# Alternating 512-column and 256-column products within a slab of the feature-major projections

### What does this kernel compute?

```python
def first_block(x, ...):
    h = rmsnorm(x, g_pre_mix[l])
    proj = jnp.einsum('bsd,de->bse', h, w_in[l]) + b_in[l]      # 2048 -> 9216
    ...                                                         # attention, convolution, gates
    y = jnp.einsum('bsd,de->bse', merged, w_o[l])
    x = x + rmsnorm(y, g_post_mix[l])
    h = rmsnorm(x, g_pre_mlp[l])
    f = jnp.square(jax.nn.relu(jnp.einsum('bsd,df->bsf', h, w_up[l])))
    f = jnp.einsum('bsf,fd->bsd', f, w_down[l])
    return x + rmsnorm(f, g_post_mlp[l])

def second_block(x, mem, ...):
    p = rmsnorm_2(h, mix_norm_w[l]) @ w_in[l]
    ...                                                         # delta rule, RWKV-7
    h = h + jnp.concatenate([o_dn, o_rw], axis=-1) @ w_out[l]
    h = h + memory_cross_attention(...)
    h = h + squared_relu_mlp(rmsnorm_2(h, ffn_norm_w[l]), ffn_w1[l], ffn_w2[l])
    return rmsnorm_2(h, final_norm_w)
```

### What was edited?

Slabs of two weight tiles outside the special cases (the token-major ones, those that take the two parts of x one after the other, and the one that starts with some products done) go through a new function. It has three steps: the first tile's four 512-column products; then, after the wait for `lo`, the second tile's 512-column products, each followed by the first tile's 256-column product of the same k; then the second tile's four 256-column products. The products, their operands and the signal at the end of the slab are the same.

```diff
+        def half_slab_behind(pe, g, par, j, slot, s):
+
+
+            for t in range(3):
+                if t == 1:
+                    pe.wait_ge(lo_ready, s + 1 + RING)
+                for k in range(KG):
+                    x = g.x[:, g.x_from + j * KG + k]
+                    if t < 2:
+                        nc.tensor.matmul(pg[:, par, t, :], lhsT=hi[:, slot, k, t * P:(t + 1) * P], rhs=x,
+                                         start=(j == 0 and k == 0), stop=False)
+                    if t:
+                        ins = nc.tensor.matmul(pg[:, par, t - 1, 0:T], lhsT=lo[:, slot, k, (t - 1) * P:t * P], rhs=x[:, 0:T],
+                                               start=False, stop=(j == g.groups - 1 and k == KG - 1))
+            ins.then_inc(slab_used, 1)
+
         def gemm_pe(pe, g, after=None, x_tiles=None, of=None, each=None, begun=0):
@@ -504,6 +520,11 @@
                             continue
                         nc.tensor.matmul(pg[:, par, t, :], lhsT=hi[:, slot, k, t * P:(t + 1) * P], rhs=g.x[:, k, :],
                                          start=False, stop=False)
+                    if not (k0 or single or g.tiles == 1):
+                        half_slab_behind(pe, g, par, j, slot, s)
+                        if each:
+                            each()
+                        continue
                     for t in range(0 if k0 else g.tiles):
                         c = t * P
                         for k in range(KG):
```

### Where does the old version spend its time?

How to read it: one execution, slowest core, us unless ns; L and a number is a source line. 1 busy time by engine, 2 the same in 40 slices (tenths; PEclk the granted TensorE clock), 3 DMA queues, 4 the chain that set the end, 5 groups by cost and what they waited for, 6 DMA issues and landing times.

```text
span 2824.8 us, 48248 instructions
## 1 busy us (share of the span) xinstructions
PE 2775.9 (98%) x18618; PEld 2405.2 (85%) x18618; DVE 1936.3 (69%) x2354; ACT 1411.8 (50%) x1807; POOL 116.7 (4%) x130
## 2 busy tenths in 40 slices
PE   9999999999999999999999999999999999999998
PEld 8888888888888888888887888788888888888886
DVE  7898887768646556465787676955877556565564
ACT  6545557566434444344666446544654344343444
POOL 0000000150000000000000000131200000000000
PEclk9999999999999999999999999999999999999999
DMA  7555545766566665666464444402546666666664
GB/s 244 184 180 177 172 157 165 234 188 199 187 194 189 191 193 186 195 190 191 140 208 138 131 121 121 141 4 77 186 157 192 193 190 190 192 189 192 189 191 151
DMA packets 415244, 487.92 MB, mean 173 GB/s; under 512 B 14960, under 2 KB 346736, under 8 KB 415072
## 3 DMA queue, kind: packets, MB, share of 16 engines
q1 hardware_dynamic: 413216, 478.55, 54.5%
q0 software_dynamic: 1856, 6.98, 0.7%
HBM read 482.33 MB, written 3.15 MB: 172 GB/s over the span
## 4 chain that ended last, share of the span: by engine, by line
PE 88%; DVE 6%; ACT 3%; issue 2%; DMA 1%; ACTq 0%; DVEq 0%; SPq 0%
PE pg L514 36%; PE pg L521 19%; PE pg L465 16%; PE pg L470 8%; DVE lo L370 2%; PE p L1214 1%; PE pg L476 1%; DVE work L924 1%; ACT hi L329 1%; PE p L1231 1%; PE p L1664 0%; DVE xa L782 0%; PE pg L1939 0%; DVE dnc L1331 0%; DVE work L902 0%
## 5 line engine op out<-in xcount | busy, mean ns | idle before, releaser
L370 DVE TENSOR_TENSOR lo<-raw,hi 128x1024 fp32r<-128x1024 f32 x895 | 1082.5, 1228 | 687.8 <-ACT hi L329 684.2
L329 ACT ACTIVATE hi<-raw 128x1024 fp32r<-128x1024 f32 (+1 forms) x894 | 935.6, 1056 | 1119.0 <-PE pg L521 658.3
L514 PE MATMUL pg<-xa,hi 128*128 128x512 f32 x4144 | 1049.1, 395 | 2.4 <-DVE work L417 1.1
L514 PEld LDWEIGHTS pg<-xa,hi 128*128 128x128 f32 x4144 | 746.5, 189 | 141.1 <-issue 1.8
L521 PEld LDWEIGHTS pg<-xa,lo 128*128 128x128 f32 x4208 | 572.9, 190 | 50.1 <-DVE lo L370 10.1
L521 PE MATMUL pg<-xa,lo 128*128 128x256 f32 x4208 | 588.2, 282 | 4.8 <-DVE lo L370 4.8
L465 PE MATMUL pg<-hi,xb 128*128 128x512 f32 x2048 | 506.0, 389 | 0.0
L465 PEld LDWEIGHTS pg<-hi,xb 128*128 128x128 f32 x2048 | 383.9, 188 | 79.4
L470 PE MATMUL pg<-lo,xb 128*128 128x512 f32 x1024 | 273.7, 389 | 0.0
L514 PE MATMUL pg<-xb,hi 128*128 128x512 f32 x896 | 226.9, 395 | 0.1
L470 PEld LDWEIGHTS pg<-lo,xb 128*128 128x128 f32 x1024 | 192.2, 188 | 39.9
(11 more groups left out here) (438 smaller groups left out, 1827.7 us busy)
## 6 DMA issues: line engine op xcount, KB each, us to landing
raw<-w_in SPq DMA_DIRECT2D x264, 512.0 KB, 4.4
raw<-ffn_w SPq DMA_DIRECT2D x256, 512.0 KB, 3.8
raw<-w_up SPq DMA_DIRECT2D x128, 512.0 KB, 3.7
raw<-w_down SPq DMA_DIRECT2D x128, 512.0 KB, 4.6
raw<-w_o SPq DMA_DIRECT2D x32, 512.0 KB, 4.6
raw<-w_out SPq DMA_DIRECT2D x32, 512.0 KB, 4.1
raw<-w_sb_out SPq DMA_DIRECT2D x16, 512.0 KB, 4.6
raw<-w_conv_out SPq DMA_DIRECT2D x16, 512.0 KB, 4.6
```

The lines of the kernel that those rows point to most:

```text
L329: nc.scalar.activation(hi[:, slot, :, 0:g.tiles * P], raw[:, slot, :, 0:g.tiles * P], ACT.Copy).then_inc(hi_ready, 1)
L370: nc.vector.tensor_tensor(lo[:, slot, :, wide_], raw[:, slot, :, wide_], hi[:, slot, :, wide_].bitcast(F32), ALU.subtract).then_inc(lo_rea ...
L514: nc.tensor.matmul(pg[:, par, t, :], lhsT=hi[:, slot, k, c:c + P], rhs=g.x[:, kk, :], start=(j == 0 and k == 0), stop=False)
```

### What were the times without the change?

| | before |
| --- | --- |
| median of 3 runs | 2820.43 us |
| profiled execution | 2824.8 us (span) |
| PE busy | 2775.9 us (98%), 18618 products |
| PEld (weight loads) busy | 2405.2 us (85%) |
| DVE (VectorE) busy | 1936.3 us (69%) |
| ACT (ScalarE) busy | 1411.8 us (50%) |
| DMA | 487.92 MB, mean 173 GB/s |

### What was predicted before the run?

TensorE, busy 98% of the span, was taken as the bound in the feature-major projections. About 0 from the order and +1 to +2 us from the earlier wait gave 2822 us, range 2800 to 2846.

### Did it help?

New time over old: 1.0036, so close to no change.

| | before | after |
| --- | --- | --- |
| median of 5 runs | 2822.73 us (2819.78 to 2823.27) | 2833.03 us (2827.82 to 2834.97) |
| ratio | | 1.0036, 95% interval 1.0023 to 1.0049 |
| profiled execution, span | 2824.8 us | 2826.0 us |
| PE busy | 2775.9 us | 2779.4 us |
| mean granted clock of TensorE in the profile | 0.995 | 0.998 |

The kernel became slower by 10.3 us, 0.36%. The interval leaves out 1, so it is a small but clear loss.

A forecast was written before the change was run, and what follows sets the result against it.

The forecast's parts named there:

- rival of +23 us: Feature-major slabs: each further change of product length costs some 6 ns, six more a slab, 2844 us; slower overall 0.31.
- alternated, the sum is the same: Feature-major slabs: eight 0.23 us and eight 0.12 us steps give 2.80 us in any order, so about 0 change.
- The wait: Wait for low parts, four products (0.92 us) earlier: +1 to +2 us; at worst 11 stops each grow, +10 us.
- Loads hidden: Weight loads in a slab start about when the product before their own starts, and seem hidden behind either length.

### Why was the prediction right or wrong?

**What the time did.** The change made the kernel slower, 2833.03 us against 2822.73 us, ratio 1.0036 (1.0023 to 1.0049). The prediction said 2822 us, which is +1.5 us on the 2820.43 us that it had for the kernel before, with no change as the likeliest case (0.49 against 0.31 for slower) and 2800 to 2846 us as its range. It doesn't say from where on it counts a time as changed; 0.36% is small, but clear of noise. The range holds the result. It does so because it was drawn wide enough for a rival of +23 us; the sum behind its centre left out most of the +10.3 us, so the range is no credit to the mechanism.

**The main cause** is the sequence of lengths. With four long products and then long and short ones alternating, a slab takes 2813 ns in place of 2793 ns. With 628 slabs that is 628 x 20 ns = 12.6 us if all of them paid it. Two runs isolate it. With only the wait for the low parts moved ahead by four products and the old order kept, the slab stayed at 2793 ns and the kernel took 2823.76 us (ratio 1.0007, 0.9998 to 1.0016). With the change's sequence of lengths but other tiles paired, the slab was 2813 ns again, step by step, and the kernel took 2833.21 us (1.0042, 1.0025 to 1.0059).

**The step that failed: "alternated, the sum is the same".** The prediction took 0.23 us behind a 512-column product and 0.12 us behind a 256-column one, whatever comes next, and concluded that eight of each give one sum in any order. The sizes were right to the 10 ns in which the timeline shows them, and 2.80 us a slab was right too. But the conclusion needed them to 1 ns: the effect is 20 ns in 2800, 0.7%. Even before the change a long product was not one size: 233, 236, 228, 233 and 231 ns for the first five of a slab and 227 for the last three. In the token-major slabs, which hold no short products, it was 226 to 227 ns, but for the first five behind a feature-major slab: 233, 236, 228, 233 and 231 ns again, though these have other operands. And in the first feature-major slab after such a stage the long ones were 226 to 227 ns. So the surplus comes due in the long products behind short ones, 26 ns over five times 227 behind a run of eight.

Long products alone took 226.7 ns on average and short ones alone 120 ns. Eight of each by these are 8 x 226.7 + 8 x 120 = 2774 ns. The kernel before took 2793, 19 ns over that sum, and the change 2813, 39 ns over it. So the median slab of neither kernel has the sum that the prediction took for granted. Rows rounded to 10 ns can't show a sum of many small terms to be zero.

**The rival was named, its price was too high.** The strongest way to the slower side was that each further change of length costs 6 ns, six more a slab, +23 us. The direction was right. Measured, the six cost 20 ns, 3.3 ns each. And it is no price per change. With four long, four short, four long and four short ones (two more changes than before) a slab cost 14 ns more, and the kernel took 2829.50 us. With each long product followed at once by a short one (fourteen more changes) the kernel took 2834.45 us, but its slabs ran at 2774 ns in some stretches, which is the sum of the lengths alone and 19 ns under the kernel before, and at about 2820 or 2830 ns in others.

**The wait: right.** The prediction counted +1 to +2 us, and at most +10 us, for waiting four products earlier for the low parts. Moved alone it cost 2.1 us in the trace up to the first feed-forward stage and nothing in those stages; the timed ratio puts it at 2 us, and does not exclude zero. The +10 us was no true bound, since it let only the 11 stops of before grow, and an earlier wait can make new ones: 13 were listed with the wait moved alone, for 7.5 us in place of 4.8.

**Loads hidden: not refuted.** The prediction took each weight load for hidden behind the product before. The load started 2 to 5 ns after the start of that product in more than nine cases of ten, in the kernel before, in the change and in the strict alternation alike, so late starts of loads do not tell the orders apart. Whether a load ends in time is not shown: its recorded length, 186 to 192 ns, is shorter than a long product's step and longer than a short one's. The Trainium skill, "TensorE: Matmul & The Clock Gate", section "Part 2: What happens when you issue a matmul", says that the next weights load while the present product runs; by the starts of the loads these traces agree in both orders. The same page's section "Back-to-back issue gap" gives, for a product's gap with no weight load counted, N/2.4 + 2.5 ns at the full clock, 216 ns for 512 columns and 109 ns for 256; the traces, with a new weight tile for each product, have 227 and 120 ns, 11 ns more for each.

**What stays open.** Order and wait add up to 14 to 15 us, and 10.3 us (6.5 to 13.8 by the interval) was measured. In the traces, 256 changed slabs and the earlier wait would put the first feed-forward mark 5.1 + 2.1 = 7.2 us late, and it was 5.43 us late, so the rest is missing from the first blocks on. Perhaps it is taken up where TensorE waits for other engines anyway; this was not isolated. Why a long product takes 227 to 241 ns by what ran before it is not shown. Changes of PSUM region alone are excluded (with the lengths together, sixteen a slab cost nothing, 2821.37 us, ratio 0.9999), and so is the change between the weight buffers `hi` and `lo` alone (256-column products from the one and then the other stayed at 120 ns each). In the kernel before, undisturbed slabs during which VectorE was busy over 90% and ScalarE over 60% of the time, and those with under 60% and under 40%, took the same 2793 ns on average to 1 ns, so their traffic is an unlikely cause. It looks as if something in TensorE or its instruction stream carries over from one product to later ones: in the strict alternation the same sixteen products had two paces, 53 of 55 changes of pace came right behind an interruption of the stream, and the pace was kept from there on. That points to it and does not name it.

### What carries over to other kernels?

Where TensorE is busy 98% of the time in a stream of thousands of products, reordering products of different length is not free, even where every weight load starts with the product before. Of the orders tried here, runs of eight products of one length gave the shortest kernel; longer runs were not tried, and strict alternation, at its faster pace, had the shorter slabs. So measure the order, and do not add up rounded step times. A difference of 20 ns in a slab of 2.8 us is read from landmarks that lie tens of slabs apart, in a stretch where both executions have the same granted clock, and not from the spans of two profiled executions, here only 1.2 us apart when the timed runs differed by 10 us.

### What did the runs show of the hardware?

- At the full clock and with a new weight tile for each product, 512 columns took 227 ns in a pure stream, and up to 241 ns in a mixed one; 256 columns took 120 ns in a run, and 112 to 121 ns directly behind a long product.
- A run of eight 256-column products made the five 512-column ones behind it take 233, 236, 228, 233 and 231 ns in place of 227, whatever operands those had.
- In the kernel before and in the change the steps are a fixed pattern that is repeated to about 1 ns from slab to slab. The change's pattern stayed when the tiles and the PSUM regions were paired in another way (2813 ns both times).
- Changes of PSUM region (sixteen in sixteen products) cost nothing with the lengths together: 2793 ns a slab, ratio 0.9999 (0.9990 to 1.0008).
- Strict alternation of long and short had two paces, 346 to 347 ns a pair and about 353 ns a pair, for the same products with the clock at the full level. It kept one of them from one interruption of the stream to the next.
